# Modulation columns in a two-layer diffusion backbone: TensorE units in attention, or VectorE dots elsewhere

**Profile.** How to read it: one execution, slowest core, us unless ns; L and a number is a source line. 1 busy time by engine, 2 the same in 40 slices (tenths; PEclk the granted TensorE clock), 3 DMA queues, 4 the chain that set the end, 5 groups by cost and what they waited for, 6 DMA issues and landing times.

```text
span 1775.7 us, 23902 instructions
## 1 busy us (share of the span) xinstructions
PE 1578.0 (89%) x9515; PEld 1364.8 (77%) x9516; DVE 765.3 (43%) x1095; ACT 644.0 (36%) x871; POOL 468.4 (26%) x361
## 2 busy tenths in 40 slices
PE   5999899989999999999699999996588998898991
PEld 3997668879999999999499766884466887686781
DVE  2206664251222222222620666427766544755742
ACT  4311444252111111111532245424355444644631
POOL 0330235345333333333443024521511010010003
PEclk6999999999999999999799989998799999999996
DMA  9320674204222222222032145211778575876834
GB/s 359 125 72 20 212 255 166 72 25 168 80 74 82 80 71 71 71 71 71 24 113 72 36 157 193 80 48 61 274 264 277 206 233 178 277 241 197 300 118 144
DMA packets 41990, 250.20 MB, mean 141 GB/s; under 512 B 4992, under 2 KB 7168, under 8 KB 15904
## 3 DMA queue, kind: packets, MB, share of 16 engines
q1 hardware_dynamic: 34912, 224.57, 35.8%
q0 software_dynamic: 6256, 21.56, 4.5%
q10 hardware_dynamic: 720, 2.62, 0.4%
HBM read 229.33 MB, written 19.46 MB: 140 GB/s over the span
## 4 chain that ended last, share of the span: by engine, by line
PE 74%; DVE 10%; DMA 6%; ACT 4%; issue 3%; POOL 3%; SPq 0%; POOLq 0%; DVEq 0%; ACTq 0%
PE ps L399 27%; PE ps L803 11%; PE ps L719 8%; PE ps L821 5%; PE ps L686 5%; DMA raw<-stream 4%; PE ps L515 3%; DVE wl L1896 2%; PE ps L548 2%; DVE smn L1623 2%; PE ps L559 2%; PE ps L412 2%; ACT wh L1445 1%; PE ps L635 1%; DVE probs L1639 1%
## 5 line engine op out<-in xcount | busy, mean ns | idle before, releaser
L1036 POOL TENSOR_TENSOR wl<-raw,wh 128x2048 fp32r<-128x2048 f32 x57 | 263.3, 4629 | 495.3 <-ACT wh L1224 476.9
L1896 DVE TENSOR_TENSOR wl<-raw,wh 128x2048 fp32r<-128x2048 f32 x96 | 219.9, 2292 | 128.6 <-ACT wh L1445 125.7
L803 PE MATMUL ps<-wh,xg 128*128 128x512 f32 x768 | 252.6, 401 | 23.4 <-issue 14.8
L399 PE MATMUL ps<-hn_h,wh 128*128 128x320 f32 x1088 | 252.3, 313 | 14.0 <-ACTq L1427 8.4
L399 PE MATMUL ps<-hn_h,wl 128*128 128x320 f32 x1088 | 249.2, 310 | 0.0
L399 PE MATMUL ps<-hn_l,wh 128*128 128x320 f32 x1088 | 249.1, 310 | 0.0
L1445 ACT CAST wh<-raw 128x2048 fp32r<-128x2048 f32 x96 | 183.2, 1910 | 110.1 <-DMA raw<-stream 33.0
L399 PEld LDWEIGHTS ps<-hn_h,wh 128*128 128x128 f32 x1088 | 182.6, 189 | 19.4 <-ACTq L1427 11.0
L803 PEld LDWEIGHTS ps<-wh,xg 128*128 128x128 f32 x768 | 147.4, 192 | 57.3 <-issue 21.7
L399 PEld LDWEIGHTS ps<-hn_l,wh 128*128 128x128 f32 x1088 | 183.2, 189 | 0.0
L399 PEld LDWEIGHTS ps<-hn_h,wl 128*128 128x128 f32 x1088 | 183.0, 189 | 0.0
(11 more groups left out here) (262 smaller groups left out, 2718.6 us busy)
## 6 DMA issues: line engine op xcount, KB each, us to landing
raw<-stream SPq DMA_DIRECT2D x203, 1024.0 KB, 5.0
sum_d<-zero POOLq DMA_DIRECT2D x7, 512.0 KB, 5.8
x<-x SPq DMA_DIRECT2D x5, 512.0 KB, 10.4
hn_d<-hrow ACTq DMA_DIRECT2D x5, 512.0 KB, 4.5
eacc<-sum_d SPq DMA_DIRECT2D x5, 512.0 KB, 5.3
y<-x SPq DMA_DIRECT2D x5, 512.0 KB, 2.6
hn_d<-zero POOLq DMA_DIRECT2D x2, 512.0 KB, 9.7
consts<-consts SPq DMA_DIRECT2D x1, 968.5 KB, 4.6
```

The source lines that it names most:

```text
L399: last = mm(o, w_of(hi[sl], k), xp[:, k, xc[0]:xc[1]], start=(k == 0 and hi is wh and xp is hn_h), stop=(k == KC - 1 and hi is wl))
L803: last = mm(bank(b + st, 0, 512), xg[h][:, kk, part, st * 128:(st + 1) * 128], w[:, k * 512:(k + 1) * 512], start=(kk == 0 and i == 0), st ...
L1036: nc.gpsimd.tensor_tensor(wl[s][:, :], raw[s][:, :], wh[s][:, :].bitcast(F32), ALU.subtract).then_inc(wl_ready, 1)
L1896: v.tensor_tensor(wl[s][:, :], raw[s][:, :], wh[s][:, :].bitcast(F32), ALU.subtract).then_inc(wl_ready, 1)
```

**Old kernel.**

| what | value |
|---|---|
| time, median of 3 | 1774.33 us |
| the profiled execution: its own time / span | 1777.54 us / 1775.7 us |
| granted TensorE clock, mean | 0.949 |
| PE busy | 1578.0 us (89%) |
| DVE busy | 765.3 us (43%) |
| ACT busy | 644.0 us (36%) |
| POOL busy | 468.4 us (26%) |
| chain of waits: PE / DVE / DMA | 74% / 10% / 6% |

**Task.**

```python
def run_layer(x, cond, l, P, rope, ctx_k, ctx_v):
    mod = silu(cond) @ P['w_ada'][l] + P['b_ada'][l]
    sh_a, sc_a, gt_a, sh_f, sc_f, gt_f = jnp.split(mod, 6, axis=-1)
    hn = rms_norm(x, P['g_attn_pre'][l]) * (1 + sc_a) + sh_a
    proj = hn @ P['w_in'][l]                 # q, k, v, f
    ...
    attn_o = diff_attention(qr, keys, vals, lam, P['g_subln'][l], lam_init)
    four_o = fourier_mix(f, P['w_fnet'][l])
    mixed = concatenate([attn_o, four_o]) @ P['w_out'][l]
    x = x + gt_a * rms_norm(mixed, P['g_attn_post'][l])
    hn = rms_norm(x, P['g_ffn_pre'][l]) * (1 + sc_f) + sh_f
    ff = swiglu(...) if l % 2 == 0 else moe_ffn(...)      # dense, then top 2 of 8 experts
    x = x + gt_f * rms_norm(ff, P['g_ffn_post'][l])
```

**Change tried.** The 40 modulation units outside the first eight leave the stream and TensorE. The same weights come as 80 transposed pieces of 128 x 1024; for each, VectorE does two dots (`tensor_tensor_reduce`), one for each conditioning vector, whose SiLU is spread over all partitions in `crow`. 24 pieces are done in layer 0's input projection and 12 in layer 1's, with `crow` in PSUM banks 4 to 7; the projection therefore uses only two pairs of banks. Four pieces are done ahead of the dense body and four in each of its ten iterations, with `crow` in SBUF. Attention keeps its order without the units. `w_fnet` is loaded after the dots of the projection; the gate rows of layer 0's feed-forward move from before the dense body to behind it; the zeroing of the sums takes its zeros from `acc`.

```diff
-ADA_STEPS = ((1, 1, 1, 1, 2), (1, 1, 1, 1, 0))
+P_LOOP = 4
+P_IN = ((0, 24), (68, 80))
+P_FIRST, P_BODY = (24, 28), 28
     for l in range(L):
         units += [("in", l, u) for u in range(8)]
-        units += ada[l]
         units += [("dft", l, 0)]
...
# TensorE, input projection
-                        b = 2 * (c % 4)
+                        b = 2 * (c % 2)
...
                 all_read()
+                pe.wait_ge(dotted, 2 * P_IN[l][1])
                 for c in range(2 * H):
                     pe.wait_ge(q_out if c % 2 == 0 else k_out, H * l + c // 2 + 1)
# TensorE, attention
                 for s in range(len(steps)):
                     scores(s)
-                    if turn is not None:
-                        ada_turn(turn)
-                        turn = None
                     if s >= 2:
                         values(s - 2)
-                    count = ADA_STEPS[l][s % NT]
-                    if count:
-                        ada(n)
-                        turn = n
-                        n += 1
                     if s:
                         turn_probs(s - 1)
-                    if count == 2:
-                        ada_turn(turn)
-                        ada(n)
...
# TensorE, dense layer
-                gate_rows(1)
                 n0 = unit_no["gate", l, 0]
...
+                gate_rows(1)
                 n = unit_no["down", l, nb - 1]
# the stream's queue
+            def piece(q, place, i=0, k=0):
+                if q >= P_IN[0][0] + len(place):
+                    sp.wait_ge(dotted, 2 * (q + 1 - len(place)) + i * (2 * k))
+                src = dram["w_adaT"][q] if not k else dram["w_adaT"][bass.ds(q + i * k, 1)].rearrange("a p n -> p (a n)")
+                sp.dma_start(place[q % len(place)][:, :], src).then_inc(piece_landed[q % 4], 16)
...
+                sp.wait_ge(crow_ready, 2 * l + 1)
+                for _ in range(4):
+                    piece(q, piece_in)
+                while n < ready - 1:
+                    unit(n)
+                for _ in range(5):
+                    piece(q, piece_in)
+                unit(n)
+                while q < last_q:
+                    piece(q, piece_in)
+                sp.wait_ge(dotted, 2 * last_q)
+                sp.dma_start(w_fn[:, :], dram["w_fnet"][l]).then_inc(fnet_landed, 16)
...
                 with sp.Fori(0, trips) as i:
-                    for j in range(RING):
-                        unit(n + j, i, RING)
+                    unit(n, i, RING)
+                    piece(P_BODY + 2, piece_ff, i, P_LOOP)
+                    piece(P_BODY + 3, piece_ff, i, P_LOOP)
+                    unit(n + 1, i, RING)
+                    piece(P_BODY + 4, piece_ff, i, P_LOOP)
+                    piece(P_BODY + 5, piece_ff, i, P_LOOP)
+                    unit(n + 2, i, RING)
# ScalarE, ahead of the projection
+                nc.scalar.activation(ps[:, 4 * BANK:8 * BANK], crow[:, :, :].rearrange("p a n -> p (a n)"), ACT.Silu).then_inc(crow_ready, 1)
# VectorE
+            def dots(q, place, row, to, first, i=0, k=0):
+                dve.wait_ge(piece_landed[q % 4], 16 * (q // 4 + 1) + i * (4 * k))
+                for c in range(2):
+                    if q + c:
+                        dve.wait_ge(dotted, 2 * q + c + i * (2 * k))
+                    v.tensor_tensor_reduce(out=dot_out[:, :], in0=place[q % len(place)][:, :], in1=row(c),
+                                           scale=1.0, scalar=first, op0=ALU.mult, op1=ALU.add, accum_out=to[:, c:c + 1]).then_inc(dotted, 1)
...
                 for c in range(4, 8):
-                    b = 2 * (c % 4)
+                    b = 2 * (c % 2)
+                    columns(q0, q0 + (6 if c == 4 else 2), piece_in, crow_ps)
                     full(dve, ("in", l, c))
...
+                columns(q0, q1, piece_in, crow_ps)
...
+                columns(*P_FIRST, piece_ff, lambda c: crow[:, c, :])
                 dve.wait_ge(sg_ready, 2)
                 products(l, ("first", l), 0, 0)
                 low_hidden(l, 0, 0)
                 dve.wait_ge(acc_zero, 1)
+                dve.wait_ge(added, ADDED_0)
+                dve.wait_ge(zero_stored, 32)
                 with dve.Fori(0, nb - 1) as i:
+                    body_columns(i)
                     dve.wait_ge(sg_ready, 4 + i * 2)
                     products(l, ("body", l), i, 1)
                     add_down(l, ("body", l), i, 1, range(2 * NT))
                     low_hidden(l, i, 1)
+                dve.wait_ge(columns_done, nb - 1)
+                gate_column(1)
                 modulation(l + 1, "pre_a")
+                gate_rows(1)
```

More of the change, by code:

```diff
@@ L56 @@
 BANK = 512
-ADA_STEPS = ((1, 1, 1, 1, 2), (1, 1, 1, 1, 0))
+N_CHUNK = 6 * KC
+P_LOOP = 4
+P_IN = ((0, 24), (68, 80))
+P_FIRST, P_BODY = (24, 28), 28
 SH_A, SC_A, GT_A, SH_F, SC_F, GT_F = range(6)
-V_BADA, V_GAPRE, V_GAPOST, V_GFPRE, V_GFPOST, V_C, V_CTX, V_SUB = 0, 48, 56, 64, 72, 80, 88, 96
+V_GAPRE, V_GAPOST, V_GFPRE, V_GFPOST, V_C, V_CTX, V_SUB = 0, 8, 16, 24, 32, 40, 48
+V_BADA = 128 - N_CHUNK
 def plan_units():
     units = [("ada", 0, u) for u in range(FIRST)]
-    ada = [[("ada", 0, u) for u in range(8, 24)] + [("ada", 1, u) for u in range(8)],
-           [("ada", 1, u) for u in range(8, 24)]]
     for l in range(L):
         units += [("in", l, u) for u in range(8)]
-        units += ada[l]
         units += [("dft", l, 0)]
@@ L174, in build @@
         top[0] += 51200
+        gate_off = top[0]
         fT = at("fT", [128, G, T], F32, m_off)
@@ L199, in build @@
         esg = at("esg", [128, 2, SLOTS], F32, m_off + 28672)
-        zero = at("zero", [128, D], F32, m_off + 46080)
+        dot_out = at("dot_out", [128, D], F32, m_off + 46080)
+        piece_in = [at(f"piece_in{b}", [128, D], F32, (m_off + 32768, gate_off)[b // 2] + 4096 * (b % 2)) for b in range(4)]
+        piece_ff = [at(f"piece_ff{b}", [128, D], F32, m_off + 15360 + 4096 * b) for b in range(2)]
         junk2 = at("junk2", [128, NT, D], F32, m_off)
         pick = at("pick", [128, NT, SLOTS], F32R, m_off + 40960)
-        gate_off = top[0]
         gate_bc = sb("gate_bc", [128, 2, D])
+        crow = at("crow", [128, 2, D], F32, gate_off)
         w_fn = at("w_fn", [128, G * 128], F32, gate_off)
@@ L222, in build @@
         vcol = sb("vcol", [128, L, 128])
-        modc = sb("modc", [128, L, 48, 2])
+        modc = sb("modc", [128, L, N_CHUNK, 2])
         mulc = sb("mulc", [128, 2 * L, KC, 2])
@@ L231, in build @@
         mhalf = sb("mhalf", [128, 20])
+        mdot = sb("mdot", [128, P_LOOP, 2])
         lamt = sb("lamt", [64, L, 4])
@@ L295, in bank, with params_of, bias, columns_at @@
             return ps[:, b * BANK + lo:b * BANK + hi]
+        def params_of(l, first, n):
+            first += l * N_CHUNK
+            return vcol[:, l, first:first + n]
+        def bias(first, n):
+            flat = vcol[:, :, :].rearrange("p l n -> p (l n)")
+            return flat[:, bass.ds(first + V_BADA, n)]
+        def columns_at(first, n):
+            return modc[:, :, :, :].rearrange("p l n a -> p (l n) a")[:, bass.ds(first, n), :]
+        def crow_ps(c):
+            return ps[:, (4 + 2 * c) * BANK:(6 + 2 * c) * BANK]
         def pair(b):
@@ L323, in build @@
         cond_act = sem("cond_act")
+        crow_landed, crow_ready = sem("crow_landed"), sem("crow_ready")
+        piece_landed, dotted = [sem(f"piece_landed{b}") for b in range(4)], sem("dotted")
+        columns_done = sem("columns_done")
+        fnet_landed = sem("fnet_landed")
         act_const = sem("act_const")
@@ L353, in build @@
                                                                   sem("tab_landed"), sem("rows_ready"))
-        zero_ready, zero_stored = sem("zero_ready"), sem("zero_stored")
+        zero_stored = sem("zero_stored")
         hn_stored, rows_here, added, all_added = sem("hn_stored"), [sem(f"rows_here{h}") for h in range(2)], sem("added"), sem("all_added")
@@ L871, in experts @@
                         fills.leave(1)
-            pe.wait_ge(params_landed, 80)
+            pe.wait_ge(params_landed, 64)
             pe.wait_ge(pool_const, 2)
@@ L965, in _ @@
                 first = unit_no["in", l, 0]
+                while n < first + RING:
+                    unit(n)
+                    n += 1
+                if l == 1:
+                    unit(n)
+                    n += 1
+                    sp.wait_ge(x_ready, 2 * NT)
+                sp.dma_start(crow[:, :, :], dram["crow"]).then_inc(crow_landed, 16)
                 while n < first + RING + 1:
@@ L972, in _ @@
                 sp.dma_start(vt[:, NT, :], dram["cache_v"][l]).then_inc(cache_landed, 16)
-                if l == 1:
-                    sp.wait_ge(x_ready, 2 * NT)
-                    sp.dma_start(w_fn[:, :], dram["w_fnet"][1]).then_inc(params_landed, 16)
+                sp.wait_ge(crow_ready, 2 * l + 1)
+                q, last_q = P_IN[l]
                 ready = unit_no["in", l, 7] + 1
```

(103 more changed lines are left out.)

19 lines of the change are left out of this document (3 added, 16 removed).

**After the run.** Slower: a run takes 0.99% more time than it did.

The kernel after takes 1791.34 us (median of six runs, 1787.37 to 1797.39); the kernel before takes 1775.14 us beside it. The ratio is 1.0099, 95% interval 1.0076 to 1.0121: about 1% slower. The profiled executions differ by a little more, 1795.6 against 1775.7 us of span.

A forecast was written before the change was run, and what follows sets the result against it. The prediction took attention's time as set by TensorE and a loop through VectorE. It summed 21 us off and 14 us on, so 7 us faster: 1768 us, range 1748 to 1790.

The forecast's parts named there:

- What the units were worth: Both attentions: removing the modulation units takes 15 us off layer 0's 113 us and 6 us off layer 1.
- The price of the clock: Both attentions: without the units TensorE waits more and is granted a lower clock; 7 us charged for both layers.
- strongest way to the other side: TensorE gets the low clock for about half of both attentions, dots end 8 us late: about 1788 us; slower overall: 0.33.
- The dots of layer 0's projection: Layer 0's input projection: 48 dots at 1.35 us, 65 us in 77; TensorE waits for the last before rotating: 4 us lost.
- Dots of layer 1's projection and of the dense body are hidden: Layer 1's 24 dots are hidden; the body's 80, 11 us an iteration, fit behind 43 us of TensorE.
- The entry to the body and the moved gate rows: Dense body: its first iteration waits for the zeroed sums and the gate rows move to the end; 3 us lost.

**Why the prediction was wrong.**

The prediction said 1768 us, 7 us faster; the kernel took 1791.34 us, 16 us slower. **The main cause is the clock of TensorE in attention.** The 40 modulation units (sixteen wide matmuls and four small ones each) were taken out of TensorE's waits for VectorE. The granted clock in the two attentions fell from 0.94 and 0.92 to 0.79 and 0.74, and the gain of taking them out shrank to 2.5 us (113.1 to 106.1 us, but 103.1 to 107.6). With five useless matmuls put into each attention step both attentions took 98.7 us at a clock of 1.00: 16.3 us less together, and the kernel took 1777.29 us, 13 to 14 us less. Nothing was left to pay for 19.6 us that the stages with the new dots and the moved gate rows lost. That second cause would have eaten the gain by itself: with the clock held up the kernel was still no faster than before (ratio 1.0025, 1.0007 to 1.0043).

Point by point, in the order in which the prediction summed:

- **What the units were worth: about right.** It took 15 us off the 113 us of layer 0's attention and 6 off layer 1's, 21 in all, by following the chain. With the clock held up they fell to 98.7 us each, 14.4 and 4.4 us less, 18.8 in all. This split is not clean: the filled attentions ran at 1.00, above the 0.94 and 0.92 of before, so a part of the 18.8 us is clock that the kernel before lacked as well. What the step brought as a whole, 2.5 us where 14 were expected, doesn't depend on the split.
- **The price of the clock: the step that failed most.** It charged 7 us for both layers, a guess from six microseconds at a clock of 0.50. The loss was 16.3 us (106.1 and 107.6 against 98.7 and 98.7 us). The transposes and the scores lie in VectorE's loop, so the low clock lengthens a turn of it, from 4.9 us (in the filled loop) to 6.4. The prediction did not follow one turn at the low clock, though the rows of before gave a hint: layer 1's attention, with 16 units in place of 24, stood at 0.92. Its strongest way to the other side had the low clock for about half of both attentions, dots 8 us late and 1788 us. The first two came: 0.79 and 0.74 are the low level for 42% and 52% of the time, and TensorE waited 7.9 us. That its time lay so near is in part luck: beside the 8 us and the 3 for the entry it leaves about 24 us for the clock, more than was lost, and it had too little for the rest.
- **The dots of layer 0's projection: right in kind, too small.** It took 1.35 us a dot; they came 1.38 us apart. It charged 4 us; the stage lost 9.9. The first dot ran at 69.6 us, 12.6 us into the window and not one transfer: the norm and the SiLU of `crow` (the two conditioning rows, spread over all partitions) stood ahead of the load. The fifth piece waited 2 us more, queued behind weight units. TensorE waited 7.9 us for the last dot and ran the rotation in 8.5 us in place of 7.1. With dots of half the width 6.6 us of the stage came back. The other 3.3 us were in no term: TensorE waited 2.1 us for a bank pair that ScalarE emptied late, with two pairs in place of four and the SiLU in front, and then ran slower for a while. That cause is read from the order of instructions and not tested alone.
- **Dots of layer 1's projection and of the dense body are hidden: right.** No wait for a dot shows in layer 1's projection, only 0.7 us for the same bank pair. The nine turns of the body took 385.9 us before and after, with VectorE at 241 us in place of 89 of the 372 us looked at.
- **The entry to the body and the moved gate rows: 3 us charged, 9.7 lost.** Before the body 3.3 us were lost although 3.6 us of gate rows had gone. The prediction looked to the zeroed sums, and no wait for them shows. The trace has TensorE waiting 2.7 us for ScalarE, where the SiLU of `crow` is new. Behind that wait 96 matmuls ran slower, at a clock of 0.63 in the first 4 us, and took about 1.8 us more than before. The wait for the first products was 2.8 us in place of 1.0: the eight dots stood in front of them. Moving these dots behind took the 1.8 us off, but the dense body gave back more; halving them brought the entry 2.5 us. Behind the body 6.4 us were lost. The gate rows moved alone, in the kernel before, cost 4.1 us there and saved 1.8 us in front; in the kernel after they took 5.5 us in place of 3.9. The last 0.7 us are the wait in layer 1's projection.

The stages up to the expert stage lost 15.8 us: 9.9, 3.3 and 6.4, less 2.5 in the attentions and 1.4 in layer 0's Fourier part, for which no cause was looked for. Against the forecast the clock is off by 9.3 us, the entry with the gate rows by 6.7, the dots of layer 0 by 5.9 and the worth of the units by 2.2.

The Trainium skill, page "TensorE: Matmul & The Clock Gate", section "What's actually happening", says that activity releases a throttle with two levels, 1.2 and 2.4 GHz. The trace agrees: the same five transposes took 1.33 us and 0.77 us. In the section "Loop structure matters more than you think" the same page shows a copy by VectorE between groups of matmuls as harmless to the clock where the next matmuls follow at once. In this loop they did not follow at once: waits for VectorE of 1.6 us on average and 2.7 us at most, one in most steps, went with a clock of 0.79 and 0.74.

**What to carry to other kernels.**

Work on TensorE that fills its waits for another engine may be free, and may even pay for itself. Before taking it out of a loop whose turns contain both TensorE and another engine, work out how the loop runs at the low clock, since both the waits and the matmuls count. When work moves to an engine with room on average, look for its latest possible start and its last consumer in that stage, and for what is queued in front of its first transfer; here the room was enough and the start 12.6 us late. Where the load of the new work depends on a prepared row, the preparation sets that start. A large elementwise operation that prepares the new work (here the SiLU of two rows of 1024) stands in some engine's order too, and here it stood twice in front of work that TensorE waited for.

**What the runs showed of the hardware.**

A dot whose inputs both lie in SBUF stood still while a split of GpSimd (it makes the low part of a weight unit) ran; one with an input in PSUM did not. The first view gives the dots' durations in the kernel after (ns, least, median, most), the second one such meeting in the dense body:

```profile
L1628 DVE CUSTOM_DVE_ANT_0 dot_out<-piece_ff,crow x80: 1216/1225/5540, 425.1 to 826.5; 128x1024 f32<-128x1024 f32 x80
L1628 DVE CUSTOM_DVE_ANT_0 dot_out<-piece_in,ps,vcol x72: 1279/1281/1283, 69.6 to 959.7; 128x1024 f32<-128x1024 f32 x72
```

```profile
512.84 4.72 POOL L1091 TENSOR_TENSOR wl<-raw,wh 128x2048 fp32r<-128x2048 f32 x1 [19.18 <-ACT wh L1278]
...
513.10 5.54 DVE L1628 CUSTOM_DVE_ANT_0 dot_out<-piece_ff,crow 128x1024 f32<-128x1024 f32 x1
```

The 72 dots with `crow` in PSUM took 1279 to 1283 ns, also beside a split: one that ran from 81.43 us for 4.65 us had three such dots beside it. Of those with `crow` in SBUF this one took 5.54 us, about its own 1.2 and the 4.5 that were left of the split. The Trainium skill, page "SBUF — State Buffer", section "Who interferes with whom", states it so: a VectorE instruction with two SBUF inputs contends with a GpSimd instruction that reads SBUF, and the port pair that they share is an exclusive lock. The trace agrees, with 5.54 us against 1.2. In the dense body it cost nothing, since VectorE had the room.

Not expected either: useless matmuls made the kernel 13 to 14 us faster, and the best number was neither none nor the most (two to a step 100.4 us in layer 0, five 98.7; eight 102.8 us in layer 1, five 98.7).
